# Two rings of gathered expert rows: four buffers in place of eight

### What is the reference?

```python
def peer_ffn(h, w_query, sub_keys, u, v):
    t = h.reshape(-1, shape[-1])
    q = (t @ w_query).reshape(n_tok, PEER_HEADS, 2, PEER_HALF)
    s = jnp.einsum('thpd,hpnd->thpn', q, sub_keys).astype(jnp.float32)
    s_top, i_top = lax.top_k(s, PEER_TOPK)
...
    best_s, best_pos = lax.top_k(cand_s, PEER_TOPK)
    experts = jnp.take_along_axis(cand_i, best_pos, axis=-1)
    gates = jax.nn.softmax(best_s, axis=-1).astype(h.dtype)
...
    def block(args):
        tb, eb, gb = args
        act = jax.nn.gelu(jnp.einsum('td,thkd->thk', tb, jnp.take(u, eb, axis=0)), approximate=False)
        return jnp.einsum('thk,thkd->td', gb * act, jnp.take(v, eb, axis=0))
```

### What does the change do?

Both rings, `u_rows` and `v_rows`, have four buffers in place of eight. Their semaphores, one for each buffer, are four and four, and each counts four landings a step in place of two; so the waits for a landing count in steps of 64 in place of 32. The start values of `u_free` and `v_free` and all waits on them follow `RING`. Nothing else changes.

```diff
-RING = 8
+RING = 4
...
             def combine(step, par, k):
 
-                pe.wait_ge(v_in[k % RING], step * 32 + 16 * (k // RING + 1))
+                pe.wait_ge(v_in[k % RING], step * (TOPK // RING * 16) + 16 * (k // RING + 1))
...
                 for k in range(TOPK):
-                    dve.wait_ge(u_in[k % RING], g * 32 + 16 * (k // RING + 1))
+                    dve.wait_ge(u_in[k % RING], g * (TOPK // RING * 16) + 16 * (k // RING + 1))
```

### Where does the old version spend its time?

The page is one execution under the profiler, slowest core; times in us unless marked ns, Lnnn a source line. Parts: engine busy times, 40 slices in busy tenths (PEclk is TensorE's granted clock), DMA queues, the critical chain, the costliest instruction groups (busy, mean ns, idle before and its releaser), DMA issues.

```text
span 3155.2 us, 27605 instructions
## 1 busy us (share of the span) xinstructions
PE 2457.7 (78%) x6577; PEld 1118.9 (35%) x6577; DVE 1768.6 (56%) x4220; ACT 676.5 (21%) x1594; POOL 1739.6 (55%) x1575
## 2 busy tenths in 40 slices
PE   7898885678877777877777887799793777778777
PEld 1134653333333333333333332344452333333322
DVE  0204645667666666666666666402646666676663
ACT  0002541122222222222122222202111222222221
POOL 0000002777777777777777777400105777777775
PEclk9999998899999999999899999997787999899999
DMA  8753013999999999999999999623017999999997
GB/s 302 281 188 107 1 41 133 334 365 384 369 363 376 357 375 367 370 361 357 394 355 369 366 373 377 264 82 108 1 34 268 380 358 371 375 381 365 361 371 275
DMA packets 281651, 919.66 MB, mean 291 GB/s; under 512 B 27078, under 2 KB 43478, under 8 KB 280614
## 3 DMA queue, kind: packets, MB, share of 16 engines
q0 software_dynamic: 225184, 823.20, 69.6%
q1 hardware_dynamic: 56336, 95.11, 8.7%
HBM read 917.07 MB, written 1.15 MB: 291 GB/s over the span
## 4 chain that ended last, share of the span: by engine, by line
PE 44%; DMA 18%; issue 16%; POOL 12%; DVE 7%; ACT 2%; POOLq 0%; DVEq 0%; ACTq 0%; SPq 0%
PE bank L663 21%; DMA work<-in_peer_u,idx_u 11%; PE bank L468 6%; DMA work<-in_peer_v,idx_v 6%; POOL work L1132 6%; POOL work L1139 6%; PE bank L430 5%; PE bank L650 4%; PE bank L482 3%; PE bank L601 1%; PE bank L540 1%; DVE work L1543 1%; PE bank L518 1%; DMA wring<-in_ada_w 1%; ACT diag L1007 1%
## 5 line engine op out<-in xcount | busy, mean ns | idle before, releaser
L663 PE MATMUL bank<-work,diag 128*128 128x512 f32 x3072 | 1543.4, 645 | 560.7 <-ACT diag L1007 295.4
L1543 DVE CUSTOM_DVE_ANT_0 work<-work 128x1024 f32<-128x1024 f32 x768 | 939.4, 1226 | 676.1 <-DMA work<-in_peer_u,idx_u 651.6
L663 PEld LDWEIGHTS bank<-work,diag 128*128 128x128 f32 x3072 | 591.1, 203 | 1431.2 <-issue 918.3
L1139 POOL DMA_INDIRECT work<-in_peer_v,idx_v x768 | 887.8, 1156 | 242.7 <-issue 196.3
L1132 POOL DMA_INDIRECT work<-in_peer_u,idx_u x768 | 822.6, 1071 | 293.0 <-issue 219.4
L1007 ACT ACTIVATE diag<-cst,mod_rows 128x128 f32<-128x128 f32 x768 | 292.1, 398 | 1156.8 <-PE bank L663 878.0
L468 PE MATMUL bank<-wring,work 128*128 128x512 f32 (+1 forms) x544 | 215.9, 561 | 2.3 <-ACT work L844 2.3
L430 PE MATMUL bank<-wring,work 128*2 128x512 f32 x384 | 170.8, 608 | 28.3 <-DMA wring<-in_ada_w 15.1
L650 PE MATMUL bank<-wring,work 128*128 (+1 forms) x768 | 173.8, 380 | 1.8 <-ACT work L844 1.7
L1085 POOL DMA_DIRECT2D mod_rows<-mod_dram x7 | 3.8, 550 | 305.6 <-PE bank L528 223.9
L650 PEld LDWEIGHTS bank<-wring,work 128*128 128x128 f32 x768 | 145.6, 190 | 39.7 <-issue 21.5
(11 more groups left out here) (179 smaller groups left out, 1760.8 us busy)
## 6 DMA issues: line engine op xcount, KB each, us to landing
wring<-in_ada_w SPq DMA_DIRECT2D x24, 2048.0 KB, 8.3
wring<-in_peer_wq SPq DMA_DIRECT2D x16, 1024.0 KB, 12.4
work<-in_peer_u,idx_u POOLq DMA_INDIRECT x768, 6.2
work<-in_peer_v,idx_v POOLq DMA_INDIRECT x768, 6.2
wring<-in_gla_w_in SPq DMA_DIRECT2D x6, 2048.0 KB, 9.3
mod_rows<-mod_dram POOLq DMA_DIRECT2D x7, 1024.0 KB, 5.7
wring<-in_attn_w_in SPq DMA_DIRECT2D x3, 2048.0 KB, 7.9
wring<-in_attn_w_out SPq DMA_DIRECT2D x2, 2048.0 KB, 7.8
```

The costliest lines, as they stand in the source:

```text
L663: mm = pe.matmul(bank[2 * par + half][:, :], diag[:, k % DIAGS, :], v_rows[:, k % RING, half * WBLK:(half + 1) * WBLK], start=(k == 0), st ...
L1139: pool.indirect_dma_start(v_rows[:, k % RING, :], None, expert_v, bass.IndirectOffsetOnAxis(idx_v[:, par, k:k + 1], 0)).then_inc(v_in[k % ...
L1543: dve.tensor_tensor_reduce(u_rows[:, k % RING, :], u_rows[:, k % RING, :], ffn_in[:, t, :], 1.0, 0.0, ALU.mult, ALU.add, act_raw[:, par, k ...
```

### What were the times without the change?

| | us |
|---|---|
| median time of 2 runs (3164.56 to 3165.09) | 3164.82 |
| span of the profiled execution | 3155.2 |
| TensorE matmul busy | 2457.7 (78%) |
| VectorE busy | 1768.6 (56%) |
| GpSimd busy | 1739.6 (55%) |
| ScalarE busy | 676.5 (21%) |
| share of 16 DMA engines' span, gather queue | 69.6% |
| combine matmuls, L663, x3072 | 1543.4 |
| idle of VectorE ended by a `u` gather, L1543 | 651.6 |

### Faster or slower?

Slower: a run takes 4.6% more time than it did.

With four buffers in each ring the kernel took 3310.11 us (median of 2 runs, 3305.57 to 3314.64) against 3164.82 us: a ratio of 1.0463, 95% interval 1.0423 to 1.0503. That is 145 us more, or 3.0 us for each of the 48 expert steps. The profiled execution has a span of 3303.7 us.

The account below looks back on a forecast made before the run. It took the bytes of the gathers to set the pace: 16.8 MB a step at 365 GB/s, 46 us. 48 steps x 0.5 us of exposed stall gave 24 us more, so 3190 us, range 3160 to 3262.

Parts of the forecast that it names:

- the place: At each expert step's start, v gather 4 waits until the first combine is over; later v gathers find slots free.
- the `u` ring of four: A slot has about 11.5 us; a u gather lands in 6.2 us and VectorE needs 1.2 us, which fits.
- the size of the stall: At v gather 4 GpSimd stalls 1.3 us, perhaps 1.6 with its own wake-up, once a step.
- the part of it that is hidden: About 1.8 us of queued DMA work and calls at their shortest cover most, leaving 0.5 us a step.
- The strongest way to the other side: Queue too shallow, or second stall at v gather 8: 2 us a step exposed, 3261 us; slower by over 2% 0.30.
- a second stall at `v` gather 8: At v gather 8, a further wait behind the query product, one way to 2 us a step exposed.

### Why was the prediction wrong?

**The main cause.** With four `v` buffers GpSimd must hold `v` gather 4, the fifth of each step, until the step's first combine is over ("combine 0", TensorE's two products of one diagonal weight matrix with one gathered `v` tile). It issues all gathers of both rings in one order, so everything behind it waits too. The mean idle time before that gather rose from 0.30 to 3.35 us a step. With eight buffers in both rings and this one wait added by hand the kernel took 3288.59 us, 124 us more than with eight; with four `u` buffers and eight `v` buffers it took 3174.35 us, a ratio of 1.0027 that its interval does not tell from 1; and with four buffers but the weights computed one `u` product earlier, which shortens the chain to the first combine, it took 3194.19 us.

**Right: the place.** The prediction named the `v` ring at the start of a step and `v` gather 4 waiting for combine 0, and said that the `u` ring of four would fit. The run with four `u` and eight `v` buffers (3174.35 us) and the one with eight of each and one wait (3288.59 us) show both. But it forecast 25 us more than before, and 145 us came: both terms of its sum were wrong, the size of the stall and the part of it that is hidden.

**Wrong: the size of the stall.** The prediction took 1.3 us, perhaps 1.6, from one step of the trace, in which the chain from `u` gather 1 to the fifth diagonal took 10.3 us. (The chain goes from this gather over VectorE's product of its tile, the weights of the step before and ScalarE's diagonal matrices to combine 0; the fifth diagonal, like `v` gather 4, waits for combine 0.) That step has the shortest chain of the 41 that can be read. In the kernel before the chain has a mean of 11.9 us and goes up to 18.2, while `v` gather 4 goes out 9.5 us after `u` gather 1. That is 2.4 us late, and in the trace after GpSimd started the held gather another 0.8 us behind the diagonal: 3.2 us, of which that trace shows 3.05. The 2.4 us stood in the trace of before, had the mean been taken; the 0.8 us did not, and the prediction allowed 0.3 for it. The chain has three parts, each with its mean in the kernel before: from the gather's start to the start of its product 6.1 us, from there through product and weights to the first diagonal 1.7 us, and from the first diagonal to the fifth 4.1 us.

The third part is long because of TensorE's clock, which the prediction left out. TensorE sits idle for about 4.5 us before combine 0, and then the granted clock is 0.50, the 1.2 GHz level, all through combine 0 in 21 of 41 steps and never above 0.71. The step that the prediction read is the one with 0.71, as its clock fell only in the middle (the stretch from its first matmul to its fifth diagonal, by windows):

```profile
1028.20:1030.93 2.73, 2.73 (x5) 1.25 (x6) 1.23 (x2) 0.82 (x3) 2.23 (x2) 0.71 1.03 402
```

From the first diagonal to the fifth takes 4.3 us where the clock is 0.50 throughout, and 2.5 us where it is 1.00, as in 32 of 39 steps of the kernel with four buffers and the weights one product earlier, which has TensorE idle for only 1.8 us before. By these rows about 1.6 us of the 3.05 us stall are an effect of the clock; this is an estimate, as no run changed the clock alone. So of the 116 us that the earlier weights gave back a part is the clock's.

**Wrong: that most of the stall is hidden.** The prediction read a DMA share of 98% at 365 GB/s as the pace of the steps, and took GpSimd's calls above their shortest length (0.93 us) for back pressure that would ease after a stall. It hid 0.8 of 1.3 us by this. In the kernel before, GpSimd was never kept waiting for a buffer to speak of: 30 of the 32 gaps between its calls in a step are about 0.30 us on average, `v` gather 0 has 0.39, and only the step's first gather has more, 1.15 us, as it waits in some steps for VectorE's expert indices. The calls, 35.7 us, and these gaps, 10.7 us, are the 46.4 us of the step. So GpSimd's own sequence sets the pace. With every gather cut to half a row and all else kept the kernel took 3208.25 us (one run): 182 GB/s in place of 365, a DMA share of 0.64, and a step of 47.5 us, no shorter than before. After the change from eight buffers to four GpSimd's idle time grew by 3.71 us a step and the calls gave back only 0.66. The share of 98% was here no sign that bytes set the pace. The Trainium skill, page "Perfetto Trace Analysis", section "DMA Instruction — SWDGE (GPSIMD)", says that the profile's end of such an instruction is when GpSimd's processors have finished generating descriptors, and not when the data has moved. The runs agree: half the bytes took the landing of the `u` gathers from 6.2 to 3.7 us, and GpSimd's calls summed to 37.8 us a step in place of 35.7.

**What the calls' length goes with.** A `u` product of VectorE (1.23 us, for each gathered `u` tile) that runs at the same time. In the kernel before, calls that touch none last 0.95 us on average (about 240 of 1344 calls), and those that start 0.25 to 0.75 us after one began last 1.53 us (267 calls). One of each, in the timeline:

```profile
1000.39 1.23 DVE L1543 CUSTOM_DVE_ANT_0 work<-work 128x1024 f32<-128x1024 f32 x1 [0.42 <-DMA work<-in_peer_u,idx_u]
1000.64 1.79 POOL L1132 DMA_INDIRECT work<-in_peer_u,idx_u  x1 [0.31 <-issue]
...
1002.73 0.94 POOL L1139 DMA_INDIRECT work<-in_peer_v,idx_v  x1 [0.30 <-issue]
```

The call that starts 0.25 us into a product takes 1.79 us, the next one 0.94 us. The same sorting gives 0.95 and 1.55 us after the change. The rule is sharper than these means: the 437 calls that start 0.1 to 1.0 us into a product all end 2.03 us after the product's start, with a spread of 0.01 us, whenever they began. With half the bytes 593 calls do the same, at 2.04 us. A call that was under way when a product began lasts 0.94 us. So the length of a call goes with the product that it meets, and not with a backlog of the DMA engines: it is the same at a DMA share of 0.98 and of 0.64. The Trainium skill, page "SBUF — State Buffer", section "SBUF: two separate sides", says that VectorE and GpSimd share a pair of ports, that an instruction of VectorE in one of its two-port modes holds it for its whole length, and that GpSimd cannot write descriptors meanwhile. The fixed end of the calls that start in a product (2.03 us after its start) fits such a lock, but no run here shows which VectorE instructions take the ports, or took VectorE's work away. Why so little of the stall is made good has then an explanation that was not tried by itself: the calls depend on what VectorE does beside them, and that work stayed.

**What is left of the 145 us.** The small waits before later `v` gathers, 1.07 us a step, came with the ring of four and are not there with eight buffers and one wait added (3288.59 against 3310.11 us). Which combine each waits for was not taken apart.

**The strongest way to the other side, as the prediction stated it,** was a queue too shallow to cover the stall, or a second stall at `v` gather 8, with 2 us a step exposed and 3261 us. It, too, was too low: the step grew by 3.1 us. And the stall came from the one wait at `v` gather 4; the second is small, with 0.37 us of idle time before `v` gather 8 against 0.30.

### What carries over to other kernels?

Before a saturated DMA share is taken as the bound, look whether the engine that issues the transfers ever waits: where its gaps between calls are all at their least (here 0.30 us), a new wait in that order is paid nearly in full. Here 3.71 us more of idle time made the step 3.10 us longer. To size a ring, compare the chain that frees a buffer with the time at which its next transfer is due as means over many steps, not from one; here one step gave 1.3 us and the means 2.4 before the wake-up of the waiting engine. Look at TensorE's granted clock in that chain as well, as a product behind an idle stretch may run at the lower level. A ring can be halved almost free if its consumers' chain is shortened with it: moving the weights one product earlier took the cost from 4.6% to 1.0%.

### What did the runs show of the hardware that was not expected?

Halving the bytes of every gather did not shorten GpSimd's gather calls taken together: the `u` calls went from 1071 to 1009 ns and the `v` calls from 1156 to 1342 ns, though the landing fell from 6.2 to 3.7 us and the rate to 182 GB/s. The length of a call goes with the moment at which it meets a VectorE product: 0.95 us without one, and a call that starts 0.1 to 1.0 us into one ends 2.03 us after the product's start (437 calls, spread 0.01 us; with half the bytes 593 calls, 2.04 us).

TensorE's granted clock was 0.50 in the first combine of most steps (all through it in 31 of 41 with four buffers), behind idle stretches of about 4.5 us, and 1.00 there in 32 of 39 steps when the idle stretch was about 1.8 us. Between the first diagonal and the fifth this made 4.3 us against 2.5.
